# A two-layer recurrent trunk with experts on one core: gate tiles and gate rows moved, the last scatter and norm by halves

### What is the reference?

```python
for i in range(2):
    h = rms_norm(x, norm_mix[i])
    if i == 0: y, S = gla_mixer(h, ...)      # gated linear attention, 4 heads, chunks of 64
    else:      y, C, n, m = mlstm_mixer(h, ...)   # matrix memory, 8 heads, chunks of 64
    x = x + y
    h = rms_norm(x, norm_ffn[i])
    if i == 0: x = x + swiglu(h, ...)        # 1024 -> 2816 -> 1024
    else:      x = x + moe_swiglu(h, ...)    # top 2 of 8 experts, 1024 -> 3584 -> 1024
return rms_norm(x, norm_final), states

# inside mlstm_mixer
q, k, v, o_pre, g_pre = split(x @ w_in)      # g_pre: 8 input gates, 8 forget gates
g = 15 * tanh((g_pre + b_gate) / 15)
i_pre, log_f = g[..., :8], log_sigmoid(g[..., 8:])
h, C, n, m = mlstm_recurrence(q, k, v, i_pre, log_f, C0, n0, m0)
y = (sigmoid(o_pre) * rms_norm(h, g_norm)) @ w_out
```

### Which lines change?

Seven places are touched. (1) Layer 1's input and forget gates, two groups of 8 products with 8 weight columns each, become one group of 8 products with 40 columns, of which 8 to 31 are other weights that nothing reads; the forget gates land on partition 32. The gate weights come by four small loads, 32-byte runs, where one had 64-byte runs. (2) The gate tile 2 of layer 1 stands between the updates of chunks 0 and 1. (3) VectorE's work on the sample queries comes behind its step for chunk 1. (4) Gate tiles 6 and 7 of both layers stand between the products that spread the norm's rows over the partitions. (5) ScalarE runs a dummy root early, ahead of the router's and ahead of the last norm's. (6) The last scatter goes by column halves over six different banks, with the squares of each half behind its add. (7) The last scaling is shared by VectorE and ScalarE, and the output is stored by halves from SyncE and ScalarE.

```diff
-            pj("gi")
-            pj("gf")
+            pj("g")
+LAST = ((GB[0], 0), (GB[1], 0), (UB[0], 0), (UB[1], 0), (TB, 0), (MB, 1))
+GATE_ROW = 32
-        w_gate = sb("w_gate", [P, KT, 2 * MH])
+        w_gate = sb("w_gate", [P, KT // 4, 2, 4, MH])
...
-                    small(w_gate[:, :, :], ins["mlstm_w_in"][0, :, 3072:3088].rearrange("(t p) n -> p t n", p=P))
+                    for a in range(KT // 4):
+                        for g in range(2):
+                            small(w_gate[:, a, g, :, :], ins["mlstm_w_in"][0, a * 4 * P:(a + 1) * 4 * P, 3072 + g * MH:3072 + (g + 1) * MH]
+                                  .rearrange("(t p) n -> p t n", p=P))
...
             for h in range(MH):
-                bk = begin(f"L1nb{h}")
-                end(pe.matmul(bk[:, 0:T], head_row[:, h, :], rows[:, 0, :], start=True, stop=True), f"L1nb{h}")
-            r_tile("L1", 6)
-            r_tile("L1", 7)
+                norm_row("L1", h)
+                if h in (2, 5):
+                    r_tile("L1", 6 + h // 5)
...
-            for a, name in enumerate(("L1gi", "L1gf")):
-                bk = begin(name)
-                end(rows_of(bk, w_gate, hT, MH * a, KT, MH), name)
+            bk = begin("L1g")
+            for kt in range(KT):
+                pe.wait_ge(h_ready, KT + kt + 1)
+                mm = pe.matmul(bk[0:GATE_ROW + MH, 0:T], w_gate[:, kt // 4, :, :, :].rearrange("p g c n -> p (g c n)")
+                               [:, kt % 4 * MH:kt % 4 * MH + GATE_ROW + MH], hT[:, kt, :], start=(kt == 0), stop=(kt == KT - 1))
+            normed[0] = None
+            end(mm, "L1g")
...
             update("L1", 0)
+            r_tile("L1", 2)
             update("L1", 1)
-            r_tile("L1", 2)
...
-            output_read(n_items)
             pe.wait_ge(*loop_before(MB, 1, n_items))
             for n in range(6):
-                scatter(n, n_items, (MB, TB)[n % 2], n // 2 + 1 - n % 2)
+                scatter(n, n_items)
...
             for kt in range(KT):
+                if kt == KT - 3:
+                    step(ac.activation(r_tok[:, :], par[:, 0:TT], ACT.Abs_reciprocal_sqrt, bias=zero))
                 bk = take(f"Mx{kt}")
...
-            for tt, (t0, n) in enumerate(TS):
-                ac.activation(h_tok[0:n, tt, :], x_acc[0:n, tt, :], ACT.Square, bias=zero[0:n],
-                              accum_out=st[0:n, 4, tt:tt + 1]).then_inc(fsq_ready, 1)
+            step(ac.activation(st[:, 5, :], par[:, 0:TT], ACT.Abs_reciprocal_sqrt, bias=zero))
+            for i, (b, k) in enumerate(LAST):
+                half, tt = divmod(i, TT)
+                n, cols = TS[tt][1], slice(half * 512, (half + 1) * 512)
+                ac.wait_ge(*loop_before(b, k + 1, n_items))
+                ac.activation(h_tok[0:n, tt, cols], x_acc[0:n, tt, cols], ACT.Square, bias=zero[0:n], scale=D ** -0.5,
+                              accum_out=st[0:n, half, tt:tt + 1]).then_inc(fsq_ready, 1)
             ac.wait_ge(fmean_ready, 1)
             ac.activation(st[:, 5, :], st[:, 4, :], ACT.Abs_reciprocal_sqrt, bias=zero).then_inc(finv_ready, 1)
...
+            for half in range(2):
+                x = x_acc[:, 0, half * 512:(half + 1) * 512]
+                ac.activation(x, x, ACT.Copy, scale=st[:, 5, 0:1]).then_inc(scaled_ready, 1)
...
                     .then_inc(norm_ready, 1)
+                if c == 1:
+                    sample_queries()
...
-            polish(st[:, 4, :], st[:, 5, :], st[:, 3, :], step)
-            for tt, (t0, n) in enumerate(TS):
-                stt(x_acc[0:n, tt, :], x_acc[0:n, tt, :], st[0:n, 5, tt:tt + 1], g_final[0:n, :], ALU.mult, ALU.mult)\
-                    .then_inc(out_ready, 1)
+            ve.wait_ge(fsq_ready, TT + 1)
+            ve.tensor_tensor(x_acc[:, 0, :], x_acc[:, 0, :], g_final[:, :], ALU.mult).then_inc(g_applied, 1)
+            ve.wait_ge(fsq_ready, 2 * TT)
+            stt(st[:, 4, :], st[:, 0, :], EPS, st[:, 1, :], ALU.add, ALU.add).then_inc(fmean_ready, 1)
...
+            for tt in range(1, TT):
+                for half in range(2):
+                    n, cols = TS[tt][1], slice(half * 512, (half + 1) * 512)
+                    stt(x_acc[0:n, tt, cols], x_acc[0:n, tt, cols], st[0:n, 5, tt:tt + 1], g_final[0:n, cols], ALU.mult, ALU.mult)\
+                        .then_inc(out_ready, 1)
```

More of the change, by code:

```diff
@@ L232, in trunk_kernel @@
         b_i = sb("b_i", [MH, 1])
-        b_f = sb("b_f", [MH, 1])
+        b_f = sb("b_f", [GATE_ROW + MH, 1])
         lr_sb = sb("lr_sb", [RANK, T])
@@ L484, in trunk_kernel @@
         finv_ready = sem("finv_ready")
+        ye_lo_ready = sem("ye_lo_ready")
+        g_applied = sem("g_applied")
+        fr_ready = sem("fr_ready")
+        scaled_ready = sem("scaled_ready")
         out_ready = sem("out_ready")
@@ L489, in trunk_kernel @@
         N_FIRST = 5
-        N_SMALL = 16 * 17
+        N_SMALL = 16 * 20
         S_DONE = 16 * NB
@@ L628, in _ @@
                     small(b_i[:, :], ins["mlstm_b_gate"][0, 0:MH].rearrange("(h a) -> h a", a=1))
-                    small(b_f[:, :], ins["mlstm_b_gate"][0, MH:2 * MH].rearrange("(h a) -> h a", a=1))
+                    small(b_f[GATE_ROW:GATE_ROW + MH, :], ins["mlstm_b_gate"][0, MH:2 * MH].rearrange("(h a) -> h a", a=1))
                     small(m_chunk[:, 0, NC:NC + NB], ins["state_mlstm_m"][0].rearrange("b h -> h b"))
@@ L680, in _ @@
                 load_first(i, following)
+            for n in range(2 * (TT - 1)):
+                tt, half = divmod(n + 2, 2)
+                t0, m = TS[tt]
+                cols = slice(half * 512, (half + 1) * 512)
+                dst = y_p[0, t0:t0 + m, cols] if tt < 2 else y_s.rearrange("b t d -> (b t) d")[:, cols]
+                sp.wait_ge(out_ready, n + 1)
+                sp.dma_start(dst, x_acc[0:m, tt, cols]).then_inc(out_stored, 16)
         @block.gpsimd
@@ L1101, in _, with norm_row @@
                 end(mm, f"L0sc{tt}")
+            def norm_row(l, h):
+                bk = begin(f"{l}nb{h}")
+                end(pe.matmul(bk[:, 0:T], head_row[:, h, :], rows[:, 0, :], start=True, stop=True), f"{l}nb{h}")
             def update(l, c):
@@ L1200, in _ @@
             for h in range(GH):
[L1201 to L1204, removed]
+                norm_row("L0", h)
+                if h in (1, 2):
+                    r_tile("L0", 5 + h)
             for m in out_tiles("L0", out_proj("L0", o0, 0)):
@@ L1423, in _, with scatter @@
             n_items = pe.value_load(tab_i[0:1, 15:16], min_val=NE, max_val=NE + MORE)
-            def scatter(n, i, b, k):
-                tt, half = n // 2, n % 2
+            def scatter(n, i):
+                half, tt = divmod(n, TT)
+                b, k = LAST[n]
+                pe.wait_ge(ye_lo_ready, half + 1)
                 pe.wait_ge(*loop_before(b, k, i))
@@ L1709, in _ @@
             first_bits(2, 3)
-            ac.wait_ge(*copied("L1gf"))
+            ac.wait_ge(*copied("L1g"))
             for r in range(2):
@@ L1832, in _ @@
                 ins_.then_inc(ye_hi_ready, 1)
-            ac.wait_ge(*loop_before(MB, 4, n_items))
-            ac.wait_ge(*loop_before(TB, 3, n_items))
-            for tt, (t0, n) in enumerate(TS):
-                ac.activation(h_tok[0:n, tt, :], x_acc[0:n, tt, :], ACT.Square, bias=zero[0:n],
-                              accum_out=st[0:n, 4, tt:tt + 1]).then_inc(fsq_ready, 1)
+            step(ac.activation(st[:, 5, :], par[:, 0:TT], ACT.Abs_reciprocal_sqrt, bias=zero))
[5 more added lines that the diff above has]
+                              accum_out=st[0:n, half, tt:tt + 1]).then_inc(fsq_ready, 1)
             ac.wait_ge(fmean_ready, 1)
             ac.activation(st[:, 5, :], st[:, 4, :], ACT.Abs_reciprocal_sqrt, bias=zero).then_inc(finv_ready, 1)
-            for tt, (t0, n) in enumerate(TS):
[L1843 to L1846, removed]
+            ac.wait_ge(g_applied, 1)
+            ac.wait_ge(fr_ready, 1)
+            for half in range(2):
+                x = x_acc[:, 0, half * 512:(half + 1) * 512]
+                ac.activation(x, x, ACT.Copy, scale=st[:, 5, 0:1]).then_inc(scaled_ready, 1)
+            for half in range(2):
+                ac.wait_ge(scaled_ready, half + 1)
+                ac.dma_start(y_p[0, 0:P, half * 512:(half + 1) * 512], x_acc[:, 0, half * 512:(half + 1) * 512])\
+                    .then_inc(out_stored, 16)
+            ac.wait_ge(out_stored, 96)
         @block.vector
@@ L2149, in _ @@
             norm_tok("L1rt")
-            free(ve.tensor_scalar(rows[:, 0, :], take("L1gi")[0:MH, 0:T], b_i[:, 0:1], None, ALU.add), "L1gi")
-            free(ve.tensor_scalar(rows[:, 1, :], take("L1gf")[0:MH, 0:T], b_f[:, 0:1], None, ALU.add), "L1gf")
+            bk = take("L1g")
+            ve.tensor_scalar(rows[:, 0, :], bk[0:MH, 0:T], b_i[:, 0:1], None, ALU.add)
+            free(ve.tensor_scalar(rows[:, 1, :], bk[GATE_ROW:GATE_ROW + MH, 0:T], b_f[GATE_ROW:GATE_ROW + MH, 0:1], None, ALU.add), "L1g")
```

(44 more changed lines are left out.)

### What does the profiler show before the change?

One profiled execution on the slowest core, in us unless ns is written; L12 is line 12 of the kernel. 1 busy time (PEld: TensorE's weight loads), 2 busy tenths in 40 slices (PEclk: granted clock), 3 DMA queues, 4 the chain that ended last, 5 costly groups with the idle time before them and its releaser, 6 DMA issues.

```text
span 1657.9 us, 22845 instructions
## 1 busy us (share of the span) xinstructions
PE 1614.0 (97%) x8546; PEld 1249.8 (75%) x8546; DVE 1191.0 (72%) x1166; ACT 980.7 (59%) x837; POOL 123.9 (7%) x173
## 2 busy tenths in 40 slices
PE   8999999999998998999999999999999999999996
PEld 6986799999897867777677677677677677777774
DVE  5633457653645443888888888888888888888887
ACT  5513343333522232777877877777777778778774
POOL 2011000000101030300000000000000000000010
PEclk9999999999997989999999999999999999999998
DMA  8444345445442154799999999999999999999992
GB/s 253 131 148 170 121 153 174 153 157 173 138 140 77 40 94 144 273 383 381 361 378 376 363 380 365 378 373 369 381 369 366 381 372 354 392 374 351 394 367 108
DMA packets 233110, 449.96 MB, mean 271 GB/s; under 512 B 15868, under 2 KB 82480, under 8 KB 233056
## 3 DMA queue, kind: packets, MB, share of 16 engines
q1 hardware_dynamic: 224752, 422.32, 71.3%
q0 software_dynamic: 7632, 24.54, 5.3%
q10 hardware_dynamic: 672, 2.36, 0.4%
HBM read 434.62 MB, written 14.57 MB: 271 GB/s over the span
## 4 chain that ended last, share of the span: by engine, by line
PE 95%; DVE 3%; ACT 1%; issue 1%; POOL 0%; DVEq 0%; POOLq 0%
PE bank L940 25%; PE bank L942 25%; PE bank L941 25%; PE bank L934 8%; PE bank L1465 1%; PE bank L1180 1%; PE bank L1029 1%; PE bank L1110 1%; PE bank L925 1%; PE bank L1146 1%; PE bank L1133 1%; PE bank L1122 1%; PE bank L1402 0%; PE bank L1290 0%; PE bank L1292 0%
## 5 line engine op out<-in xcount | busy, mean ns | idle before, releaser
L2401 DVE TENSOR_TENSOR w_lo<-ring,w_hi 128x2048 fp32r<-128x2048 f32 x337 | 771.0, 2290 | 122.2 <-ACT w_hi L1787 119.8
L1787 ACT ACTIVATE w_hi<-ring 128x2048 fp32r<-128x2048 f32 x337 | 645.4, 1918 | 225.1 <-PE bank L942 224.2
L940 PE MATMUL bank<-w_hi,xg_hi 128*96 128x512 f32 x896 | 355.8, 397 | 1.0 <-DVE xg_lo L2411 1.0
L942 PE MATMUL bank<-w_hi,xg_lo 128*96 128x512 f32 x896 | 354.0, 395 | 0.0
L941 PE MATMUL bank<-w_lo,xg_hi 128*96 128x512 f32 x896 | 351.7, 393 | 0.0
L940 PE MATMUL bank<-work_split 128*128 128x288 f32 (+2 forms) x840 | 246.3, 293 | 3.3 <-DVE work_split L2114 2.6
L942 PEld LDWEIGHTS bank<-w_hi,xg_lo 128*96 128x96 f32 x896 | 144.5, 161 | 62.8
L941 PE MATMUL bank<-work_split 128*128 128x288 f32 x648 | 191.0, 295 | 0.0
L942 PE MATMUL bank<-work_split,ring_lo 128*128 128x288 f32 x648 | 190.9, 295 | 0.0
L940 PEld LDWEIGHTS bank<-w_hi,xg_hi 128*96 128x96 f32 x896 | 144.6, 161 | 61.2 <-DVE w_lo L2401 2.0
L941 PEld LDWEIGHTS bank<-w_lo,xg_hi 128*96 128x96 f32 x896 | 145.1, 162 | 59.9
(11 more groups left out here) (424 smaller groups left out, 1829.2 us busy)
## 6 DMA issues: line engine op xcount, KB each, us to landing
ring<-in_moe_w_gu_dram SPq DMA_DIRECT2D x225, 1024.0 KB, 6.1
ring<-in_moe_w_down_dram SPq DMA_DIRECT2D x112, 1024.0 KB, 6.1
ring<-in_ffn_w_gu_dram SPq DMA_DIRECT2D x22, 1024.0 KB, 5.1
ring<-in_gla_w_in_dram SPq DMA_DIRECT2D x12, 1024.0 KB, 9.7
ring<-in_mlstm_w_in_dram SPq DMA_DIRECT2D x12, 1024.0 KB, 5.2
ring<-in_ffn_w_down_dram SPq DMA_DIRECT2D x8, 1024.0 KB, 5.1
out_dram<-work POOLq DMA_DIRECT2D x9, 512.0 KB, 3.3
ring<-in_gla_w_out_dram SPq DMA_DIRECT2D x4, 1024.0 KB, 5.0
```

Source lines behind the costliest of these rows:

```text
L940: pe.matmul(out, w_hi_, x_hi, start=first, stop=False, skip_group_check=True)
L942: return pe.matmul(out, w_lo_, x_hi, start=False, stop=last, skip_group_check=True)
L1787: ac.activation(w_hi[:, j % SPLIT, :], src, ACT.Copy).then_inc(whi_ready, 1)
L2401: ve.tensor_tensor(w_lo[:, j % SPLIT, :], src, w_hi[:, j % SPLIT, :].bitcast(F32), ALU.subtract)\
```

### What were the times without the change?

| what | value |
|---|---|
| median of 3 runs | 1662.35 us (1656.62 to 1670.69) |
| the profiled execution: its time, its span | 1660.21 us, 1657.9 us |
| PE busy, VectorE, ScalarE | 97%, 72%, 59% |
| expert loop on PE, all turns | about 676 to 1638.7 us |
| granted clock, 528 to 545 us / 600 to 609 / 656 to 667 / 1638 to 1658 | 0.80 / 0.86 / 0.73 / 0.74 |
| update of layer 1's chunk 0 on PE (8 records) | 529.95 to 531.94 us |
| VectorE on the sample queries (L2262 to L2269) | 531.96 to 535.50 us |
| low part of layer 1's fifth weight slot (VectorE L1916) | done at 458.37 us |
| last piece added to `x_acc` (L2436), last scaling (L1872) | done at 1645.84, 1655.34 us |
| ScalarE's table load ahead of the router's root (L1773) | 659.51 us, 1.28 us long |
| SyncE's issue of the small load of `w_gate` | 2.87 us |

### Did it help?

The edit saved 1.2% of the run time.

The changed kernel took 1641.91 us (median of 4 runs, 1638.55 to 1645.22), against 1666.52 us (4 runs, 1656.62 to 1671.28) for the kernel before in the same session. The ratio is 0.988, with a 95% interval of 0.9854 to 0.9906: 1.2% faster, or about 20 us. The medians lie further apart, 24.6 us, because the four runs of the kernel before are spread over 15 us; in the two later sessions its median was 1661.55 and 1659.74 us. The profiled execution of the changed kernel took 1640.4 us with a span of 1638.6 us, 19.3 us under the 1657.9 us of before.

A forecast was written before the change was run, and what follows sets the result against it. PE was taken as the limit, busy 97% of the span, nearly 963 us of it the untouched expert loop. Savings of 7 + 1.7 + 2.8 + 0.9 + 5.7 = 18 us (1.1%) gave 1644 us, range 1635 to 1654.

The forecast's parts named there:

- Updates: Layer 1's state updates: 5.2 us of waiting before the second and 1.8 us of its slow run go, 7 us.
- Gate rows: Layer 1's gate products: 32 records become 16, 4 us off PE; VectorE's chain lets only 1.7 us count.
- Norm rows: Products spreading the norm's rows: stalls go, 2.3 us in layer 1 and 0.5 us in layer 0.
- Router's table: Ahead of the router: loading ScalarE's table early gives 0.9 us.
- Behind the loop: After the expert loop: shorter squares, no table load, earlier scatter and shorter last scaling give about 5.7 us together.
- The clock: PE's granted clock was lower just where it waited, so closing gaps may give a little more; no size given.
- The way to slower: Small loads delay the ring's fourth load 8.6 us, stalling layer 0; moved tiles only shift waits: about 1665 us.

### Why was the prediction right, and where its terms missed?

The forecast was 1644 us, range 1635 to 1654, faster by 18 us; measured were 1641.91 us, about 20 us faster by the ratio, and 19.3 us between the two profiled spans. The mechanism of the largest term was right. That the sum came so close is in part luck: about 2.5 us of clock that it did not count made up for terms that were too large. The main cause is the bank wait between layer 1's first two state updates: with the order of the updates and of the sample queries put back, the kernel took 1653.2 us (1661.55 us for the kernel before in that session), waited 5.25 us for VectorE's adds again, and the stretch from the first update to the first chunk output went from 7.44 to 15.71 us. The second cause is the chain behind the expert loop (5.25 us by the two traces; 6.5 us with it put back, of which 1.2 us is a lower clock in that execution), the third the norm rows of layer 1 (3.9 us, of which 2.1 us is clock).

- **Updates, forecast 7 us.** The step was that a wait of 5.24 us goes and that the second update takes 2 us and not 3.78. Between the traces the stretch from the first update to the first chunk output went from 15.15 to 7.44 us, or 7.7 us; 0.5 us of it is the gate tile, which in the kernel before ran partly at the low clock (4.51 against 4.04 us). The forecast did not say that one half would nearly do: the moved queries alone brought 6.2 us and the moved tile alone 6.6, of 8.3 for both.
- **Gate rows, 4 us off PE, 1.7 counted.** The products went from 7.93 to 4.08 us, and PE then waited 1.82 us for VectorE's low part of the next weights; with the two products back layer 1's key transposes came 1.71 us later. The argument that VectorE's chain limits the gain held: that low part was done at 457.4 us and not at 458.4. But the sum stopped there: 0.8 us was lost between the key transposes and the updates (32.05 us against 31.25), where TensorE's clock was low in both kernels and lay over more of the changed kernel's work.
- **Norm rows, 2.3 us in layer 1 and 0.5 in layer 0.** This term was mis-sized in both halves. In layer 1 the forecast took 16 records for 4 us and the rest for stalls; without stalls they took 4.47 us, so the stalls were 1.9 us, and as much again came from TensorE's clock: with the block of rows put back, the granted clock from 596 to 603 us was 0.51 in place of 1.00 and the two gate tiles took 10.02 us in place of 8.16; altogether 3.5 us with it put back (0.2 us came back in the output tiles), 3.9 between the traces. In layer 0 there was no stall worth taking: with the old order at full clock the stretch took 22.25 us against 22.71 with the new one. The 1.2 us that the traces show there is the low clock of the kernel before.
- **Router's table, 0.9 us.** From the end of layer 1's first output tiles to the experts' ranks it took 36.75 us in place of 37.62, so 0.87 us. The load took 1.28 us. The Trainium skill, "ScalarE: Activation LUTs", section "What ACT_TABLE_LOAD costs", has about 1283 ns for the load itself, which the trace agrees with. What it saves is less than its length, since 0.4 us of it had run beside two small steps of VectorE.
- **Behind the loop, 5.7 us.** Measured 5.25 us, with two misses that partly cancel. The last add came at 1630.11 us, 17.6 us behind the last turn's transposes against 19.25 before, so 1.7 us came ahead of it where 1 us was counted. Behind it 4.6 us were counted and 3.6 came: the load is gone (1.1 us less between the squares and the root) and the scaling takes 2.73 us, but the squares ended 1.4 us behind the last add and not 0.8, and from the end of VectorE's scaling to the end of the span it took 3.1 us in place of 2.6.
- **The clock, "may give a little more".** The reason given, that the clock was low just where PE waited, held only in part: in the kernel before it was 0.53 from 514 to 525 us with PE busy throughout. It gave, net, about 2.5 us between the two traces: 1.2 us at layer 0's norm rows, 0.5 at the updates, 1.7 in gate tile 4 of layer 1 and 2.1 at layer 1's norm rows, less 1.5 in the dense layer, 0.8 ahead of the updates and 0.7 between them and gate tile 4. Only the part at the updates and at layer 1's norm rows follows the order of the work in the runs: the clock was low in both kernels that had the old order there and full in the six that had not. That is one profiled execution of each kernel, so it is a coincidence in time that fits, and no more is shown. In layer 0 the old order of norm rows had the clock low behind them in the kernel before (0.66 from 165 to 170 us) and full when that order was put back. Gate tile 4 ran in 4.08 us in four of the eight profiled kernels and in 5.6 to 5.8 in the other four, with the same code; that 1.7 us is where the low clock happened to fall. The Trainium skill, "TensorE: Matmul & The Clock Gate", section "Part 1: The HAM clock gate", says that the default state is throttled and activity releases it, and that the activity is observed in a rhythm of the chip's own that does not start with the kernel; that the same tile lands now in and now out of a slow period agrees with it.
- **The way to slower** (three more small loads hold back the weight ring by 8.6 us) did not come: SyncE's issues of the gate weights took 6.4 us in place of 2.9, and the ring's next load was issued 1.0 us later, at 24.97 us, since the load of `w_a` behind them took 0.51 us in place of 2.91, and PE reached layer 0's norm rows at 163.60 us against 163.63.

Left open: the 1.5 us in the dense layer. In all eight profiled kernels PE waits 2.63 us there for VectorE. Six of them, with the new order of norm rows in layer 0, then ran at the low clock, from 350 to 353 us into the span on, and the two with the old order did not; whether the order 190 us earlier decides that was not tried.

### What carries over to other kernels?

Where an engine waits for a buffer, look at what the engine that frees it does first, and fill the gap from one side before both: here either half alone brought 75 to 80% of the gain. A product saved on the busiest engine counts only up to the next hand-over, so follow the other engine's chain to the point where they meet. For gains of a few microseconds compare stretches between the same instructions, with the clock beside them; the four executions of the changed kernel lay 6.7 us apart, and those of the kernel before 14.7 us.

### What did the runs show of the hardware?

TensorE's low level (granted 0.5, 1.2 of 2.4 GHz) came not only behind long waits. With layer 1's norm rows in one block it fell (0.51 over 7 us) while the products with 8-row operands ran, though PE had not been idle for more than 0.2 us at a time in the 16 us before. The kernel before also ran low where PE was busy throughout, with small products (by stretch: length, busy time of PE, PEld, VectorE, ScalarE, GpSimd, granted clock, DMA share, GB/s):

```profile
507.00:514.00 7.00, 7.00 (x40) 6.00 (x40) 2.59 (x4) 4.21 (x4) 0.00 (x0) 0.96 0.00 0
514.00:525.00 11.00, 11.00 (x53) 10.67 (x53) 3.22 (x5) 2.10 (x2) 0.00 (x0) 0.53 0.01 1
```

And one and the same wait was followed by it in one kernel and not in another. In the dense layer the kernel before waited as long as the changed one; its next product ran at full speed (granted 1.00 from 352 to 354 us), the changed kernel's at half (0.50 from 351 to 353 us). First the line of the kernel before, then that of the changed kernel:

```profile
351.74 0.40 PE L940 MATMUL bank<-work_split 128*128 128x288 f32 x1 [2.63 <-DVE work_split L2114]
350.48 0.61 PE L955 MATMUL bank<-work_split 128*128 128x288 f32 x1 [2.63 <-DVE work_split L2147]
```

Each such low period cost 1.5 to 1.9 us (1.5 in the dense layer, 1.7 in gate tile 4, 1.9 in the gate tiles behind the norm rows), as large as most of the single parts of this change. And 16 matmul records with 40 weight columns took 4.08 us where 32 records with 8 columns took 7.93: the extra columns cost nothing that shows.
